# Order of two products, two updates and two copies in the levels of a triangular inverse

### Which function is being tuned?

```python
def step(S, inp):
    r_t, w_t, k_t, v_t, a_t, b_t = inp
    sa = jnp.einsum('bhij,bhj->bhi', S, a_t)
    S = S * w_t[:, :, None, :] + sa[..., None] * b_t[:, :, None, :] + v_t[..., None] * k_t[:, :, None, :]
    y = jnp.einsum('bhij,bhj->bhi', S, r_t)
    return S, y

_, ys = lax.scan(step, S0, xs, reverse=reverse)
```

### Which lines change?

In each level the product and the update of the plain inverse (`ddm`, `dup`) now come before those of the transposed one (`dtm`, `dtup`), and ScalarE copies W before TS. VectorE waits for both products before its first update, as before the change it waited for the transposed one's product and TS.

```diff
@@ ScalarE, pair: per level l and half d
                             else:
                                 w("dtup", nn - 2)
                                 w("ddm", nn - 2)
+                        w("wmm", nn)
+                        A.activation(W[d][:].rearrange("p a b -> p (a b)"), PB[4 - d][:, 0:T], ACT.Copy).then_inc(s["wev"].sem, 1)
+                        if l < LV - 1:
                             A.activation(in_blocks(TS[d][:].rearrange("p a b -> p (a b)"), l), woven(DT, l, 2 * d, 2).bitcast(f32), ACT.Copy)\
                                 .then_inc(s["tse"].sem, 1)
-                        w("wmm", nn)
-                        A.activation(W[d][:].rearrange("p a b -> p (a b)"), PB[4 - d][:, 0:T], ACT.Copy).then_inc(s["wev"].sem, 1)
                         if l == 3 and d == 0 and d1 is not None:
                             dense(2, d1)
                         if l in (3, 4) and d == 1:
@@ VectorE, pair
                         w("dtm", nn)
                         if l < LV - 1:
+                            w("ddm", nn)
                             w("tse", nn)
+                        if l < LV - 1:
+                            half = woven(Dm, l, 2 * d, 2)
+                            inc(V.tensor_tensor(half, half.bitcast(f32), in_blocks(PB[5 if d == 0 else 2][:, 0:T], l), ALU.add), "dup")
                         half = woven(DT, l, 2 * d, 2)
                         inc(V.tensor_tensor(half, half.bitcast(f32), in_blocks(PB[6 if d == 0 else 7][:, 0:T], l), ALU.add), "dtup")
-                        if l < LV - 1:
-                            w("ddm", nn)
-                            half = woven(Dm, l, 2 * d, 2)
-                            inc(V.tensor_tensor(half, half.bitcast(f32), in_blocks(PB[5 if d == 0 else 2][:, 0:T], l), ALU.add), "dup")
@@ TensorE, blocks_d
-                    for h in range(2):
-                        x = M(in_blocks(bt[:, P * h:P * h + P], l), W[d][:, h, :], woven(DT, l, 2 * d + h, 1), start=True, stop=True)
-                    inc(x, "dtm")
                     if l < LV - 1:
                         w("tse", nn)
                         for h in range(2):
                             x = M(bd[:, P * h:P * h + P], TS[d][:, h, :], W[d][:, h, :], start=True, stop=True)
                         inc(x, "ddm")
+                    for h in range(2):
+                        x = M(in_blocks(bt[:, P * h:P * h + P], l), W[d][:, h, :], woven(DT, l, 2 * d + h, 1), start=True, stop=True)
+                    inc(x, "dtm")
```

### What did one profiled run look like?

One profiled execution on the slowest core, in us unless ns is written; L12 is line 12 of the kernel. 1 busy time (PEld: TensorE's weight loads), 2 busy tenths in 40 slices (PEclk: granted clock), 3 DMA queues, 4 the chain that ended last, 5 costly groups with the idle time before them and its releaser, 6 DMA issues.

```text
span 2284.6 us, 39096 instructions
## 1 busy us (share of the span) xinstructions
PE 2122.5 (93%) x14475; PEld 1914.8 (84%) x14475; DVE 1315.9 (58%) x2119; ACT 921.7 (40%) x1544; POOL 356.5 (16%) x424
## 2 busy tenths in 40 slices
PE   6999997999999999999999887879999999999996
PEld 6999996988888888888888776778988979889794
DVE  4666465566667666666766634454545555454454
ACT  4555332444434444444444323343434334334342
POOL 0000001333333333333333320000000000000000
PEclk9999998999999999999999868989999999999998
DMA  6546654322222232223221304535565655556552
GB/s 194 148 130 165 180 140 129 81 69 71 79 79 68 72 79 79 64 70 79 71 69 49 111 1 147 166 111 178 179 176 179 175 180 184 167 182 183 170 180 91
DMA packets 415085, 281.25 MB, mean 123 GB/s; under 512 B 14042, under 2 KB 372668, under 8 KB 414012
## 3 DMA queue, kind: packets, MB, share of 16 engines
q1 hardware_dynamic: 414620, 277.43, 42.0%
q10 hardware_dynamic: 416, 3.15, 0.3%
HBM read 278.46 MB, written 2.10 MB: 123 GB/s over the span
## 4 chain that ended last, share of the span: by engine, by line
issue 51%; PE 35%; DVE 6%; POOL 4%; ACT 2%; DMA 0%; SPq 0%; POOLq 0%; DVEq 0%; ACTq 0%
PE bank L1378 6%; PE bank L1379 5%; PE bank L1380 5%; PE bank L1583 3%; PE bank L1633 2%; PE bank L1648 2%; PE bank L1394 1%; PE bank L1395 1%; PE bank L1396 1%; PE bank L1653 1%; POOL st L1302 1%; POOL CT L1324 1%; DVE wlo L770 1%; PE bank L1754 1%; PE bank L1450 1%
## 5 line engine op out<-in xcount | busy, mean ns | idle before, releaser
L1378 PE MATMUL bank<-xT,whi 128*128 128x256 f32 x2784 | 822.1, 295 | 13.2 <-PE bank L1396 5.1
L770 DVE TENSOR_TENSOR wlo<-raw,whi 128x2048 fp32r<-128x2048 f32 (+1 forms) x286 | 533.0, 1864 | 492.2 <-ACT whi L424 431.3
L1379 PE MATMUL bank<-xT,whi 128*128 128x256 f32 x2784 | 788.3, 283 | 0.0
L1380 PE MATMUL bank<-xT,wlo 128*128 128x256 f32 x2784 | 787.8, 283 | 0.0
L1378 PEld LDWEIGHTS bank<-xT,whi 128*128 128x128 f32 x2784 | 534.6, 192 | 23.2 <-issue 18.4
L1379 PEld LDWEIGHTS bank<-xT,whi 128*128 128x128 f32 x2784 | 535.1, 192 | 1.2
L1380 PEld LDWEIGHTS bank<-xT,wlo 128*128 128x128 f32 x2784 | 533.3, 192 | 0.0
L424 ACT ACTIVATE whi<-raw 128x2048 fp32r<-128x2048 f32 x166 | 316.9, 1909 | 287.9 <-PE bank L1396 287.9
L1394 PE MATMUL bank<-whi,ft 128*128 128x512 f32 x512 | 205.3, 401 | 12.3 <-PE bank L1396 9.3
L1395 PE MATMUL bank<-wlo,ft 128*128 128x512 f32 x512 | 202.2, 395 | 0.0
L1396 PE MATMUL bank<-whi,ft 128*128 128x512 f32 x512 | 202.1, 395 | 0.0
(11 more groups left out here) (214 smaller groups left out, 3092.7 us busy)
## 6 DMA issues: line engine op xcount, KB each, us to landing
raw<-in_w_in SPq DMA_DIRECT2D x106, 1024.0 KB, 6.0
raw<-in_w_ffn_up SPq DMA_DIRECT2D x64, 1024.0 KB, 6.3
raw<-in_w_ffn_down SPq DMA_DIRECT2D x64, 1024.0 KB, 5.0
raw<-in_w_out SPq DMA_DIRECT2D x16, 1024.0 KB, 5.0
raw<-in_w_in SPq DMA_DIRECT2D x4, 768.0 KB, 4.6
xtok<-in_x SPq DMA_DIRECT2D x2, 1024.0 KB, 5.9
upg<-in_g_up SPq DMA_DIRECT2D x16, 128.0 KB, 3.4
hres<-in_x ACTq DMA_DIRECT2D x1, 2048.0 KB, 8.9
```

The source lines that it names most:

```text
L770: x = V.tensor_tensor(wlo[:, u_static % 2, part], raw[:, u_static % 4, part], whi[:, u_static % 2, part].bitcast(f32), ALU.subtract)
L1378: M(bank[:, 0:T], h, xT[:, k, 0, :], start=k == 0, stop=False)
L1379: M(bank[:, 0:T], h, xT[:, k, 1, :], start=False, stop=False)
L1380: x = M(bank[:, 0:T], l, xT[:, k, 0, :], start=False, stop=k == KT - 1)
```

### How long did it take before?

| what | before |
|---|---|
| time, median of 3 | 2285.89 us (2285.77 to 2287.3) |
| profiled execution, its own time | 2286.4 us |
| span of its trace | 2284.6 us |
| TensorE matmul busy | 2122.5 us, 93% |
| VectorE busy | 1315.9 us, 58% |
| ScalarE busy | 921.7 us, 40% |
| GpSimd busy | 356.5 us, 16% |
| granted TensorE clock, mean of the span | 0.965 |
| window 778 to 801 us (a pair's inverse): TensorE busy, clock | 21.88 of 23.00 us, 1.00 |
| window 1322 to 1348 us (the last pair's inverse): TensorE busy, clock | 20.72 of 26.00 us, 0.58 |

### What was predicted before the run?

TensorE was taken to set the inverse's pace, busy 21.88 of 23 us; a net 0.3 us for each of 15 pairs (4.5 us) plus 0.7 us in the last pair made 5.2 us, 2291 us, 8 times in 10 between 2285 and 2297 us.

### What happened to the run time?

Run time stayed within half a per cent, up by 0.15%.

The changed kernel takes 2290.16 us (median of 20 runs, 2288.59 to 2291.22), the kernel before 2286.18 us (20 runs, 2284.7 to 2291.47). The ratio is 1.0015, 95% interval 1.0009 to 1.0021: slower by 0.15%; the medians lie 4.0 us apart. The profiled execution's trace spans 2288.0 us (before 2284.6 us).

What follows compares the result with a forecast made beforehand.

Steps and rivals of the forecast that it cites:

- the waits for TS: TensorE's first product waits some 0.3 us for TS in level 4 and again behind the cut after it: 0.6 us per pair.
- the part that comes back: TensorE's 0.30 us idle time at level 6, read as waiting for the plain update, should go with that update made first.
- the term for the last pair: Without filler, the later TS copy costs 0.15 us in each of four or five levels of the last pair, 0.7 us.
- The net: Steady loss after the wait at level 6 goes: 0.3 us for each of 15 pairs, 4.5 us.
- The other side: Earlier plain update ends level 6's waits, filler covers later TS: saves 0.4 us per pair, 2280 us; faster by over 0.2%: 0.09.

### Why was the prediction right in its sum and wrong in its terms?

The forecast was 2291 us from 2285.9 us, slower by 5.2 us; measured were 2290.16 us against 2286.18 us, slower by 4.0 us. The mechanism was read rightly: the waits for TS and the part that comes back are in the trace. But the term for the last pair was too small, the part that comes back has only half the reason given for it, and the clock was not reckoned with at all. A pair's length is here the median time from one mark to the next in the loop; the mark is an instruction that GpSimd does once per pair, and offsets are counted from it.

**The main cause** is ScalarE's copy of TS behind that of W, together with TensorE's first product of a level now needing TS. Over 13 pairs of the loop the weight loads of these products waited 18.0 us for TS, where before the change they had waited 9.9 us for W: 0.62 us more per pair, of which about half comes back at level 6. With only the two TS copies that stand in front of weight cuts (levels 3 and 4, half 1) put back before W, the length of a pair falls from 60.87 to 60.49 us, that before the change (60.50 us). With all TS copies put back, the last pair's inverse falls from 18.54 to 16.59 us (before 16.60 us). The later copy does no harm by itself: in the kernel before, with only W put ahead of TS, a pair takes 60.37 us, and there the transposed product goes first and needs W alone. Nor do TensorE's waits for TS alone make a pair longer than it was: with TS as late as in the change, and the same 18.0 us of waits, but each update of VectorE waiting for its own product only, a pair takes 60.33 us. So the steady loss goes when either the two late copies or VectorE's wait for two products is undone.

**Two waits of 0.3 us per pair: right.** The prediction let TS stand ahead of a weight cut, which would make that cut and the copies behind it end one copy later, in level 4 and again in level 5. The first product of level 4 starts 0.32 us later in the pair (21.34 against 21.02 us), that of level 5 0.63 us later (24.53 against 23.90 us).

**0.3 us come back ahead of level 6: right in size, half right in its reason.** The reason given was that the plain update is made first and TensorE comes later anyway. The idle time of TensorE's weight loads ahead of the product of level 6 fell from 0.48 to 0.18 us, the product is only 0.33 us later, and it does wait for the plain update behind VectorE's weight cut, not for GpSimd, which the profile names. But the head start of the plain update is no net gain: VectorE now begins its updates only after both products, and that starts the cut 0.3 us later. With all TS copies put back a pair took 60.60 us, not the 60.2 us that a real gain would have given. With the waits split, each update behind its own product, a pair took 60.33 us, 0.54 us less than changed. What happened is that one of TensorE's two waits was hidden: the product of level 6 hangs on VectorE's chain, which had moved by the first wait (0.33 us) plus the wait for both products (0.34 us) less one addition (0.33 us). The net was put at 0.3 us per pair and is 0.37 us.

**0.7 us in the last pair: too small.** It was 1.94 us. The step that failed was to take the end of TS against the start of the product before the change, 0.15 us per level (0.13 us by the rows), as if the product could begin the moment its copy ends. It begins 0.14 us after that (1339.29 to 1339.43). The last pair has no filler, so TensorE goes round with ScalarE in each level: from the start of the four products that form W for the two halves to the first product that uses it took 1.22 us (1338.95 to 1340.17) and takes 1.57 us (1337.86 to 1339.43), and the level takes 3.32 instead of 2.93 us.

**The clock was not in the sum.** Fifteen pairs at 0.37 us and 1.94 us of the last one make 7.5 us, more than the 4.0 us between the medians and the 3.4 us between the two traces. The traces show what offsets the rest. The first product of the first pair's inverse, ahead of which nothing was changed, starts at 417.63 instead of 420.09 us, 2.5 us earlier, mostly because TensorE's full clock came back earlier (from 400 to 405 us its granted clock was 1.00 instead of 0.56); and one interval of the trace before was 61.89 us, 1.4 us longer than its neighbours, at a lower clock. That leaves 3.6 us. So the sum came out near the forecast by luck: a loss that was put too low met an offset that nobody had put in. The offset is not of these two traces alone: the granted clock of a whole execution was 0.965 to 0.968 in the 20 runs of the changed kernel, 0.967 in ten of them, and 0.962 to 0.966 in 25 runs of the kernel before, 0.965 in thirteen. At 0.965 the changed kernel took 2291.0 us (mean of 3 runs) and the kernel before 2285.9 us (mean of 13), 5.1 us apart. Whether the offset belongs to the change is open.

**The other side** that the prediction named was that the filler covers the later TS while the earlier plain update ends the waits at level 6, for 2280 us. In levels 2 and 3 the filler did cover it: the first products start at most 0.09 us later. In levels 4 and 5 it covered nothing, since there it ended just when W used to be ready.

### What carries over to other kernels?

When two products of a step need different copies, put first the one whose copies are ready first, and order the copies by what the first product needs; a reordering on one engine must be followed through the others. Give each consumer its own wait: to wait for two results ahead of the first use can cost all that an earlier order gains. Before moving an instruction on an in-order engine, look at what stands behind it: here a 0.4 us copy taken out of idle time and put in front of a 1 us copy made the copies behind that end 0.3 us later.

### What was not expected of the hardware?

TensorE's clock fell to half inside the loop, in some pairs and not in others. The window of each engine's busy time, the granted clock and the traffic (PEclk is the third number from the end) of two neighbouring pairs before the change:

```profile
1013.17:1075.06 61.89, 59.13 (x435) 53.18 (x435) 41.16 (x89) 25.91 (x57) 22.34 (x26) 0.97 0.28 73
1075.06:1135.54 60.48, 58.37 (x435) 52.42 (x435) 41.26 (x89) 25.82 (x57) 22.34 (x27) 1.00 0.28 75
```

The instructions are the same, but between 1015.2 and 1019.2 us the granted clock was 0.55 to 0.60 in means over 2 us, so mostly at its level of 1.2 GHz, and the pair is 1.4 us longer. In the 10 us ahead of that TensorE's rows leave next to no gap, but in the last 7 us of them (from 1008.2) it started 32 matmuls, where the filler has 44 in 5 us. That does not tell the pairs apart: the same stretch of the next pair (from 1070.1) has 32 as well, and the clock stayed at 1.00. Of the intervals of the loop one is like that in the kernel before, two with only W put ahead of TS in it, and one in the changed kernel with the transposed update first again; none is in the changed kernel, nor in the three variants of it that keep the plain update first. These are four in 39 against none in 52, one trace of each kernel, too few to say whether VectorE's order has a part in it.

Ahead of the first pair, where the instructions are the same, the clock came back at different times. The same window before and after:

```profile
400.00:405.00 5.00, 5.00 (x25) 4.25 (x23) 1.35 (x4) 0.00 (x0) 1.80 (x2) 0.56 0.00 0
```

```profile
400.00:405.00 5.00, 5.00 (x42) 4.78 (x41) 1.08 (x3) 0.00 (x0) 1.81 (x2) 1.00 0.00 0
```

TensorE is busy for all 5 us in both, with 25 matmuls at a clock of 0.56 and 42 at 1.00. At the filler's step of 0.12 us the 17 matmuls are some 2 us, an estimate; that is most of the 2.5 us by which the first inverse starts earlier.
